# Feed-forward norm: first group row by row over four banks, residual adds and output norm split over GpSimd and VectorE

## The edit

In the first group of the feed-forward, each of the first eight activation rows is multiplied for four banks as it comes (pieces 0 to 3), and then the other eight rows bank by bank; all groups of the input projection now take first half-pieces of four banks, then second ones, and the loads follow that order. GpSimd adds the even rows of the residual, with the low halves of pieces 4 to 7 between its last ones; VectorE adds the odd rows. ScalarE squares each row behind its high half and splits pieces 4 to 7 among the last rows. VectorE sums the squares by a tree of adds. The clearing of `mix` is gone: the first feed-forward half is copied, not added. In the output norm GpSimd and ScalarE take rows 10 to 15 and VectorE rows 0 to 9.

```diff
 # SyncE
                     for q in range(8):
+                        half, b = q // 4, q % 4
-                             one(a["w_fi"][bass.ds(i * 4 + (h * HALF * 2 + q // 2), 1), :, (q % 2) * 1024:(q % 2) * 1024 + 1024]))
+                             one(a["w_fi"][bass.ds(i * 4 + (h * HALF * 2 + b), 1), :, half * 1024:half * 1024 + 1024]))
 # GpSimd
+            def even_residual(k):
+                pool.wait_ge(S("mix_normed"), k + 1)
+                nc.gpsimd.tensor_tensor(xres[:, k, :], xres[:, k, :], mix[:, k, :], ALU.add).then_inc(S("x2_even"), 1)
...
+                if first:
+                    for q in range(4):
+                        low_half(FF0 + q + 1, q, 8)
+                    pool.wait_ge(S("x_again"), 16)
+                    for k in range(0, 12, 2):
+                        even_residual(k)
+                    low_half(FF0 + 5, 4, 8)
+                    even_residual(12)
+                    low_half(FF0 + 6, 5, 8)
+                    even_residual(14)
+                    low_half(FF0 + 7, 6, 8)
+                    low_half(FF0 + 8, 7, 8)
...
+            pool.wait_ge(S("ff_rstd"), 1)
+            for n, k in enumerate(range(Y_DVE, KD)):
+                pool.wait_ge(S("mix_gained"), n + 1)
+                nc.gpsimd.tensor_tensor(mix[:, k, :], mix[:, k, :], rstd[:, :], ALU.mult).then_inc(S("ff_normed_pool"), 1)
+                if n:
+                    pool.wait_ge(S("ff_normed_pool"), n)
+                    nc.gpsimd.tensor_tensor(xres[:, k - 1, :], xres[:, k - 1, :], mix[:, k - 1, :],
+                                            ALU.add).then_inc(S("y_made_pool"), 1)
 # TensorE
-                        block_of(use_ff[h][b], b, [(p, 2 * b, 8, x_hi, x_lo, 0) + made,
-                                                   (p + 1, 2 * b + 1, 8, x_hi, x_lo, 8) + made])
-                        if b == 1:
+                    for k in range(6):
+                        pe.wait_ge(S("x2_lo_made"), k + 1)
+                        for b in range(4):
+                            tile_products(b, b, k, k, x_hi, x_lo, k == 0, False)
+                    pe.wait_ge(S("x2_lo_made"), 8)
+                    for b in range(4):
+                        tile_products(b, b, 6, 6, x_hi, x_lo, False, False)
+                        tile_products(b, b, 7, 7, x_hi, x_lo, False, False).then_inc(S("w_used"), 1)
+                    for b in range(4):
+                        products(base + 4 + b, 4 + b, b, 8, x_hi, x_lo, 8, False, True, "x2_lo_made" if b == 0 else None)
+                        if b == 2:
                             sum_squares("x2_ss")
 # ScalarE
+            early_split(FF0 + AHEAD)
             root(M[0][:, 0:T], rstd[:, :], "mix_std", "mix_ss_all")
             for k in range(KD):
-                act.wait_ge(S("x2_made"), k + 1)
+                act.wait_ge(S("x2_odd" if k % 2 else "x2_even"), k // 2 + 1)
                 nc.scalar.activation(x_hi[:, k, :], xres[:, k, :], ACT.Copy, scale=V("g_pre2", k)).then_inc(S("x2_hi_made"), 1)
-            nc.scalar.activation(mix[:, :, :], xres[:, :, :], ACT.Square).then_inc(S("x2_sq"), 1)
+                nc.scalar.activation(mix[:, k, :], xres[:, k, :], ACT.Square).then_inc(S("x2_sq"), 1)
+                if 10 <= k < 14:
+                    early_split(FF0 + 4 + k - 10)
...
-                run(base, HALF // 2, [8] * 8, {1: silu(0), 3: high(0), 5: silu(1), 7: high(1)})
+                run(base, HALF // 2, [8] * 8, {4: silu(0), 6: high_then_silu, 7: high(1)})
...
+            for k in range(Y_DVE, KD):
+                act.wait_ge(S("ff_sq"), k + 1)
+                nc.scalar.activation(mix[:, k, :], mix[:, k, :], ACT.Copy, scale=V("g_post2", k)).then_inc(S("mix_gained"), 1)
 # VectorE
-            for k in range(KD + 2):
+            for k in range(KD + 3):
                 if k < KD:
-                    link(v.scalar_tensor_tensor(mix[:, k, :], mix[:, k, :], V("g_post", k), rstd[:, :], ALU.mult, ALU.mult))
-                if k > 1:
...
-                if k < KD:
-                    sync()
-                    v.tensor_tensor(xres[:, k, :], xres[:, k, :], mix[:, k, :], ALU.add).then_inc(S("x2_made"), 1)
-            dve.wait_ge(S("x2_sq"), 1)
-            v.tensor_reduce(ssum2[:, :], mix[:, :, :].rearrange("p k t -> p t k"), AX.X, ALU.add).then_inc(S("x2_ss"), 1)
+                    v.scalar_tensor_tensor(mix[:, k, :], mix[:, k, :], V("g_post", k), rstd[:, :], ALU.mult,
+                                           ALU.mult).then_inc(S("mix_normed"), 1)
+                if k <= KD and k % 2 == 0 and k > 0:
+                    dve.wait_ge(S("mix_normed"), k)
+                    v.tensor_tensor(xres[:, k - 1, :], xres[:, k - 1, :], mix[:, k - 1, :], ALU.add).then_inc(S("x2_odd"), 1)
+                if k > 2:
+                    dve.wait_ge(S("x2_hi_made"), k - 2)
+                    v.scalar_tensor_tensor(x_lo[:, k - 3, :], xres[:, k - 3, :], V("g_pre2", k - 3),
+                                           x_hi[:, k - 3, :].bitcast(F32), ALU.mult, ALU.subtract).then_inc(S("x2_lo_made"), 1)
+            dve.wait_ge(S("x2_sq"), KD)
+            for n in (8, 4, 2):
+                link(v.tensor_tensor(mix[:, 0:n, :], mix[:, 0:n, :], mix[:, n:2 * n, :], ALU.add)); sync()
+            v.tensor_tensor(ssum2[:, :], mix[:, 0, :], mix[:, 1, :], ALU.add).then_inc(S("x2_ss"), 1)
             flip("x2_std", "x2_rstd")
-            v.memset(mix[:, :, :], 0.0).then_inc(S("ff_sum"), 1)
...
-            for k in range(KD):
-                link(v.scalar_tensor_tensor(mix[:, k, :], mix[:, k, :], V("g_post2", k), rstd[:, :], ALU.mult, ALU.mult))
-            sync()
-            for k in range(KD):
-                v.tensor_tensor(xres[:, k, :], xres[:, k, :], mix[:, k, :], ALU.add).then_inc(S("y_made"), 1)
+            for k in range(0, Y_DVE, 2):
+                for kk in (k, k + 1):
+                    link(v.scalar_tensor_tensor(mix[:, kk, :], mix[:, kk, :], V("g_post2", kk), rstd[:, :], ALU.mult, ALU.mult))
+                sync()
+                v.tensor_tensor(xres[:, k:k + 2, :], xres[:, k:k + 2, :], mix[:, k:k + 2, :], ALU.add).then_inc(S("y_made"), 2)
```

More of the change, by code:

```diff
@@ L1318, in build @@
         LEAD = 16
+        Y_DVE = 10
         END_MORE = 8
@@ L1383, in _, with low_half @@
             nc.gpsimd.nop().then_inc(S("w_lo_made"), RING)
-            for name, base, turns, pat in phases():
-                with pool.Fori(0, turns) as i:
-                    for q, tiles in enumerate(pat):
[L1387 to L1391, removed]
+            def low_half(made, q, tiles):
+                n = tiles * P
+                pool.wait_ge(S("w_hi_made"), made)
+                nc.gpsimd.tensor_tensor(w_lo[:, q % RING, 0:n], w_raw[:, q % RING, 0:n],
+                                        w_hi[:, q % RING, 0:n].bitcast(F32), ALU.subtract).then_inc(S("w_lo_made"), 1)
@@ new lines, in even_residual @@
+            def even_residual(k):
+                pool.wait_ge(S("mix_normed"), k + 1)
+                nc.gpsimd.tensor_tensor(xres[:, k, :], xres[:, k, :], mix[:, k, :], ALU.add).then_inc(S("x2_even"), 1)
+            for name, base, turns, pat in phases():
+                first = int(base == FF0)
+                if first:
[10 more added lines that the diff above has]
+                    low_half(FF0 + 8, 7, 8)
+                with pool.Fori(first, turns) as i:
+                    for q, tiles in enumerate(pat):
+                        low_half(i * len(pat) + (base + q + 1), q, tiles)
@@ L1393, in _ @@
+            pool.wait_ge(S("ff_normed_pool"), KD - Y_DVE)
+            nc.gpsimd.tensor_tensor(xres[:, KD - 1, :], xres[:, KD - 1, :], mix[:, KD - 1, :],
+                                    ALU.add).then_inc(S("y_made_pool"), 1)
         @block.tensor
@@ L1397, in _, with tile_products @@
                 nc.tensor.nop().then_inc(S(f"evac{b}"), 1)
+            def tile_products(q, b, k, kx, hi, lo, first, last):
+                wh = w_hi[:, q % RING, k * P:(k + 1) * P]
+                wl = w_lo[:, q % RING, k * P:(k + 1) * P]
+                out = G[b][:, 0:T]
+                pe.matmul(out, wh, hi[:, kx, :], start=first, stop=False)
+                pe.matmul(out, wh, lo[:, kx, :], start=False, stop=False)
+                return pe.matmul(out, wl, hi[:, kx, :], start=False, stop=last)
             def products(p, q, b, tiles, hi, lo, k0, first, last, halves_made=None):
@@ L1404, in products @@
                         pe.wait_ge(S(halves_made), k0 + k + 1)
[L1405 to L1410, removed]
+                    mm = tile_products(q, b, k, k0 + k, hi, lo, first and k == 0, last and k == tiles - 1)
                 mm.then_inc(S("w_used"), 1)
@@ L1485, in _ @@
                     for b in range(4):
-                        p, made = base + 2 * b, ("x2_lo_made" if b == 0 else None,)
-                        block_of(use_ff[h][b], b, [(p, 2 * b, 8, x_hi, x_lo, 0) + made,
```

(72 more changed lines are left out.)

## The program it belongs to

```python
def _rmsnorm(x, g, eps=1e-6):
    y = xf * lax.rsqrt(jnp.mean(xf * xf, axis=-1, keepdims=True) + eps)
    return (y * g.astype(F32)).astype(x.dtype)
...
mix = jnp.einsum('btd,de->bte', merged, p['w_out'])
x = x + _rmsnorm(mix, p['norm_post_mix'])
hf = _rmsnorm(x, p['norm_pre_ffn'])
gu = jnp.einsum('btd,df->btf', hf, p['w_ff_in'])
g, u = jnp.split(gu, 2, axis=-1)
ff = jnp.einsum('btf,fd->btd', jax.nn.silu(g) * u, p['w_ff_out'])
x = x + _rmsnorm(ff, p['norm_post_ffn'])
```

## Where the time went without the edit

| | |
|---|---|
| time, median of 3 runs | 2343.03 us (2339.76 to 2345.65) |
| span of the profiled execution | 2340.7 us |
| TensorE busy | 2169.3 us (93%) |
| VectorE, ScalarE, GpSimd busy | 796.2, 746.6, 1314.4 us |
| one GpSimd low half of a piece, 128x1024 (L1390) | 2406 ns mean, x548 |
| one ScalarE high half of a piece, 128x1024 (L1531) | 1038 ns mean |
| one matmul by x_hi, w_hi (L1408) | 320 ns mean, overlapping the next |
| chain that ended last | PE 39%, issue 39%, POOL 20%, DVE 1% |

### Its profile

One profiled execution on the slowest core, in us unless ns is written; L12 is line 12 of the kernel. 1 busy time (PEld: TensorE's weight loads), 2 busy tenths in 40 slices (PEclk: granted clock), 3 DMA queues, 4 the chain that ended last, 5 costly groups with the idle time before them and its releaser, 6 DMA issues.

```text
span 2340.7 us, 40593 instructions
## 1 busy us (share of the span) xinstructions
PE 2169.3 (93%) x15845; PEld 2101.5 (90%) x15845; DVE 796.2 (34%) x1152; ACT 746.6 (32%) x874; POOL 1314.4 (56%) x552
## 2 busy tenths in 40 slices
PE   6889899997889999999989979999999999999996
PEld 6888888886879999799979959999999999999995
DVE  4353626436463332421774471111100011111334
ACT  4233233333322221233332333333333333333331
POOL 5554454443644443366666626666666666666663
PEclk9999999997989998999999969999999999999998
DMA  5544344444433332255665414444445444444552
GB/s 205 174 145 140 130 154 145 134 136 128 146 106 120 111 117 90 87 192 183 214 215 175 152 43 155 151 149 148 140 144 151 149 151 146 150 152 139 148 148 89
DMA packets 137613, 336.65 MB, mean 144 GB/s; under 512 B 35493, under 2 KB 64525, under 8 KB 136882
## 3 DMA queue, kind: packets, MB, share of 16 engines
q1 hardware_dynamic: 87792, 296.35, 39.9%
q10 hardware_dynamic: 49730, 38.98, 5.3%
HBM read 311.41 MB, written 23.88 MB: 143 GB/s over the span
## 4 chain that ended last, share of the span: by engine, by line
PE 39%; issue 39%; POOL 20%; DVE 1%; POOLq 0%; ACT 0%; DVEq 0%
POOL w_lo L1390 20%; PE bank L1408 13%; PE bank L1409 13%; PE bank L1410 13%; DVE mix L1808 0%; DVE xres L1811 0%; POOLq L1385 0%; POOLq L1389 0%; DVE rstd L1677 0%; DVE term L1787 0%; DVE term L1784 0%; DVE a_lo L1790 0%; ACT a_hi L1643 0%; POOLq L1390 0%; PE bank L1421 0%
## 5 line engine op out<-in xcount | busy, mean ns | idle before, releaser
L1390 POOL TENSOR_TENSOR w_lo<-w_raw,w_hi 128x1024 fp32r<-128x1024 f32 (+1 forms) x548 | 1314.2, 2406 | 993.0 <-ACT w_hi L1598 506.1
L1408 PE MATMUL bank<-x_hi,w_hi 128*128 128x320 f32 x3360 | 1074.0, 320 | 75.5 <-POOL w_lo L1390 56.2
L1409 PE MATMUL bank<-x_lo,w_hi 128*128 128x320 f32 x3360 | 1057.0, 315 | 0.0
L1410 PE MATMUL bank<-x_hi,w_lo 128*128 128x320 f32 x3360 | 1056.2, 314 | 0.0
L1408 PEld LDWEIGHTS bank<-x_hi,w_hi 128*128 128x128 f32 x3360 | 647.8, 193 | 95.0 <-issue 45.9
L1409 PEld LDWEIGHTS bank<-x_lo,w_hi 128*128 128x128 f32 x3360 | 648.6, 193 | 1.3
L1410 PEld LDWEIGHTS bank<-x_hi,w_lo 128*128 128x128 f32 x3360 | 647.7, 193 | 0.0
L1531 ACT ACTIVATE w_hi<-w_raw 128x1024 fp32r<-128x1024 f32 x369 | 382.7, 1038 | 485.1 <-PE bank L1410 409.7
L1598 ACT ACTIVATE w_hi<-w_raw 128x1024 fp32r<-128x1024 f32 x172 | 178.7, 1055 | 311.2 <-PE bank L1410 151.6
L1408 PE MATMUL bank<-a_hi,w_hi 128*128 128x320 f32 x704 | 218.4, 310 | 5.2 <-DVE a_lo L1790 5.2
L1409 PE MATMUL bank<-a_lo,w_hi 128*128 128x320 f32 x704 | 218.1, 310 | 0.0
(11 more groups left out here) (322 smaller groups left out, 1495.5 us busy)
## 6 DMA issues: line engine op xcount, KB each, us to landing
w_raw<-in_w_f SPq DMA_DIRECT2D x212, 512.0 KB, 4.0
w_raw<-in_w_fi SPq DMA_DIRECT2D x176, 512.0 KB, 3.8
w_raw<-in_w_fo SPq DMA_DIRECT2D x64, 512.0 KB, 3.5
front_scratch<-ev ACTq DMA_DIRECT2D x106, 160.0 KB, 2.7
w_raw<-in_w_br SPq DMA_DIRECT2D x32, 512.0 KB, 6.3
w_raw<-in_w_o SPq DMA_DIRECT2D x32, 512.0 KB, 3.7
w_raw<-in_w_fo SPq DMA_DIRECT2D x32, 384.0 KB, 3.1
arena<-front_scratch SPq DMA_DIRECT2D x16, 640.0 KB, 4.9
```

Of the source, the lines that this page charges most:

```text
L1390: nc.gpsimd.tensor_tensor(w_lo[:, q % RING, 0:n], w_raw[:, q % RING, 0:n], w_hi[:, q % RING, 0:n].bitcast(F32), ALU.subtract).then_inc(S(" ...
L1408: pe.matmul(out, wh, hi[:, k0 + k, :], start=first and k == 0, stop=False)
L1409: pe.matmul(out, wh, lo[:, k0 + k, :], start=False, stop=False)
L1410: mm = pe.matmul(out, wl, hi[:, k0 + k, :], start=False, stop=last and k == tiles - 1)
```

## A guess before measuring

The prediction took TensorE to starve behind the norm: 25 us given back less 8 us for GpSimd beside VectorE is a gain of 17 us, less 3 us in the output norm, so 2343 becomes 2329 us, range 2319 to 2338.

## Measured

Run time stayed within half a per cent, down by 0.21%.

The changed kernel takes 2338.2 us (median of 20 runs, 2332.3 to 2346.2) against 2343.7 us (20 runs): ratio 0.9979, 95% interval 0.9971 to 0.9988. That is 0.2% faster, some 5 us, where 14 us were forecast (2343 to 2329 us).

A forecast was written before the change was run, and what follows sets the result against it.

The forecast's parts named there:

- What bounds the kernel in the norm: Where the change acts, TensorE starves behind the norm, losing near 29 us in all before the change.
- This would give back 25 us: Norm: TensorE busy nearly from the first row, shorter reduction, pieces 4 to 7 earlier; 25 us back if nothing else waited.
- The nine-microsecond reduction: Norm: the 9.11 us reduction the scale waits for becomes a tree of about 15 row additions, some 5 us.
- I take 8 us off: Norm: GpSimd's eight adds and four low halves stretch VectorE's rows and tree; last row and scale late, 8 us off.
- the 2220 ns adds of an earlier stage: VectorE adds reading two SBUF operands: 2220 ns on average among low halves, 485 ns with GpSimd idle.
- The output norm, 3 us lost: At the end: VectorE's work is cut, but GpSimd adds twelve operations on the same memory; a loss of 3 us counted.
- 18 less 14: Output norm: if VectorE and GpSimd exclude each other, 18 us stand where 14 us stood.
- the estimated 0.8 us: Each GpSimd operation in the output norm was put at 0.8 us; its residual adds likewise, by columns from a low half.
- The sum: Whole kernel: 2343 less 17 in the norm plus 3 at the end gives 2329 us.
- within 0.3%: Whole kernel: the case that the time changes by no more than 0.3%, given a chance of 0.10.
- the first term: Norm: the 25 us given back if nothing else waited, before 8 us are taken off.
- Adds split over two engines: Norm: GpSimd's eight adds, estimated at 0.8 us each, fall among VectorE's rows and tree; part of the 8 us off.

## Afterwards

### Why the prediction was wrong

"The norm" below is the stretch from the start of the first reciprocal (norm of the mixer output) to the first read-out of the feed-forward's second product: 359.2 us in the kernel before, 350.4 us in the changed one, and 348.4 us in another profile with the same norm.

**The main cause.** The new order could give back some 22 us in the norm, an estimate: 18 us were measured with GpSimd's four low halves cut short, and 4 us lie in the wait below. Of these, 7 to 9 us are lost again because VectorE and GpSimd exclude each other while GpSimd makes four low halves among VectorE's last rows, and 4 us because the split of piece 8 stands behind the scale of the second norm. With the four low halves cut from 1024 to 64 columns (the only thing changed, and the rest of them left out) TensorE's waits for the last rows fell from 6.3 to 1.7 us, the norm was 7.1 to 9.1 us shorter and the kernel took 2331.8 us instead of 2338.2 us. With the splits of pieces 8 and 9 moved ahead of the root, a 3.96 us wait vanished and the kernel took 2332.3 us. The output norm takes back another 3 us of what is left.

**What bounds the kernel in the norm: right.** TensorE starved there, and feeding four banks from each row cured it for the first rows: 94 matmuls from 1350 to 1370 us instead of 47.

**"This would give back 25 us": the step that failed.** The prediction took TensorE's loss in the kernel before for 29 us and credited 25 us of it to the new order, if nothing else waited. With the low halves cut short the norm gained only 18 us (359.2 to 341.2 us). The loss itself was summed too high: 47 matmuls of 142 in 20 us are 13.4 us lost, not 15, and with 8 and 6 us for the other two stretches that is 27 us. Above all the sum went from that loss to a full TensorE and left out what the new order itself makes wait:

- The split of piece 8 stands behind the scale. The nine-microsecond reduction did become a tree of 5.7 us, but its matmul stands behind the third bank, 4.1 us after the sum is ready (1388.1 and 1392.2 us). ScalarE splits piece 8 only after root, read-out and silu, and TensorE waits 3.96 us for it, with full low halves and with short ones alike. The scale itself came later than before: the second reciprocal starts 45.9 us after the first, against 39.0 us in the kernel before, and 36.7 us with the low halves cut short, so its lateness belongs to the 8 us of the next step.
- TensorE starts only 6.3 us after the reciprocal, 1.0 us later than with all adds on VectorE, and at half clock, which the prediction did not count for the new order: 0.52 was granted from 1350 to 1360 us, and 0.66 again from 1380 to 1390 us, behind the waits for rows.

Of the 7 us missing, the wait for piece 8 makes 4 us; how the rest divides between the start, the clock and the loss summed too high is not shown.

The ring of weight pieces has four slots (`RING = 4`), not eight as the description of the kernel ahead of the prediction says. By rows over four banks all four pieces are held until the eighth row, so ScalarE's split of piece 4 waits 3.2 us for its slot, with the next row's high half behind it in its queue. On TensorE that costs 1.0 us. This wait is gone with short low halves, so it is a part of the 7 to 9 us and not of the missing 7 us.

**"I take 8 us off" for GpSimd beside VectorE: right.** It cost 7.1 to 9.1 us: 4.6 us in waits for rows, 1.0 us in the wait for piece 4, and the rest where TensorE was left at a lower clock behind them. The 8 us were argued from the 2220 ns adds of an earlier stage (a mean over adds of 0.49 us and of 2.6 to 2.7 us) and set by judgement, not worked out operation by operation. The Trainium skill states the mechanism in "SBUF — State Buffer", section "Who interferes with whom": a VectorE instruction with two SBUF inputs contends with a GpSimd one that reads SBUF, and the shared ports are an exclusive lock. The traces agree: x_lo took 2.3 us beside a low half and 0.54 us without, while a read-out from PSUM at 1401.03 us took 0.47 us under running low halves. Another order did not save it: with all rows ahead of the low halves the last row came 10 us sooner, the tree took 11.8 us instead of 5.7, and the norm stayed at 348.7 us. Nor was it GpSimd's own queue: with no row added by GpSimd, TensorE still waited 6.2 us for the last rows.

**The output norm, 3 us lost: right in sign and size, partly by luck.** It took 23.5 us from its reciprocal to the end, 20.4 us in the kernel before and 20.7 us with it put back on VectorE alone. The prediction's own terms give 4 us (18 less 14), of which it counted 3 us. Only 2.1 us of the loss lie ahead of VectorE's last add; the remaining 0.7 to 1.0 us lie behind it, where GpSimd's rows are stored last, and the prediction had no term for that. A GpSimd operation on 320 columns took 1.17 us there, not the estimated 0.8 us. In device time the difference is too small to be separated (ratios to the kernel before 0.9972 with it put back and 0.9979 with the whole change, intervals overlapping).

**The sum.** Forecast: 25 less 8 less 3 is 14 us. Measured by the traces: 18 less 9 less 3 is 6 us, and 5 us by the times. With 18 us in place of 25 us the forecast sum would have given 2336 us. That the range reached only to 2338 us and that within 0.3% had a chance of one in ten rested on the first term.

**Adds split over two engines.** The prediction priced only their cost. With the even rows' adds back on VectorE rows came every 1.33 us instead of 1.44 us, and the kernel took 2335.9 us, not clearly apart from 2338.2 us: the split gives nothing.

### What to carry to other kernels

An elementwise operation moved from VectorE to GpSimd was no parallel work here, where both read two tensors from SBUF: price each at its own time plus the other's, and look for what else GpSimd runs in that stretch, since one long operation holds up the short one beside it for its whole length. When an order of work is changed to feed an engine sooner, list what each in-order queue will now meet first (a ring slot held longer, a scale that comes later, the next piece's split behind it) before crediting the whole idle time as gain. Compare intervals between two fixed instructions, not spans, when the difference is a few microseconds.

### What the runs showed of the hardware

The exclusion works both ways: with the even rows' adds on VectorE, three of its operations in a row took 2.6 to 2.7 us, one for each low half; and four low halves with VectorE's tree beside them took 13.4 us, where four alone would take 9.6 us (4 times 2.4 us).

GpSimd's cost has a fixed part: 0.32 us for 64 columns of a low half, 0.88 us for a residual add of 320 columns without VectorE in its way, 2.4 us for 1024 columns. The line through these is about 0.18 us and 2.2 ns for each column, an estimate. The estimate of 0.8 us by columns alone was too low, and beside VectorE it was 1.03 to 1.17 us on average. The Trainium skill, in "GPSIMD Engine Reference", section "Engine selection", calls two-input operations about twice as slow as on VectorE. The traces agree roughly: 0.88 against 0.49 us.

TensorE's clock fell far from the change in some executions. Behind a wait of 2.6 us near 2155 us, ahead of the second half's output product, the changed kernel's profile shows half clock:

```profile
2155.00:2160.00 5.00, 4.52 (x17) 4.53 (x18) 0.16 (x1) 0.45 (x1) 2.36 (x1) 0.50 0.41 117
2160.00:2165.00 5.00, 5.00 (x31) 5.00 (x30) 0.00 (x0) 1.06 (x1) 1.78 (x1) 0.83 0.21 83
```

The kernel before was granted 1.00 behind the same wait, and so were three of the kernels of the experiments (output norm put back, splits behind the rows, adds on VectorE). The kernel with short low halves was granted 0.50 there, like the changed one, and the one with pieces 8 and 9 split ahead 0.68. The stretch from the last `a_lo` to the first read-out took 13.7 us instead of 10.9 us: 2.8 us, more than half of what the whole change gains. What decides it is not shown.
